# Routing of a PEER layer: candidate sums moved to GpSimd, the choice among them made one head later, and low parts formed by adding DMAs

## The chip, the cores and the metric

The kernel runs on 1 core of one Trainium2 chip. The metric is the device time of one launch in microseconds (us). Engines are named as in the profile: PE is TensorE (matmul), PEld its weight load, DVE is VectorE, ACT is ScalarE, POOL is GpSimd, SP is SyncE. SPq and ACTq are the DMA issues of SP and ACT.

## The reference

One layer of a hybrid backbone runs over 640 tokens (128 of a prompt, 512 latents): a norm and projection, SSD scans and attention side by side, a gated merge, and then a PEER channel mixer. Of this the change touches the routing of PEER alone:

```python
q = (xi @ w_pq).reshape(TOK_BLOCK, PEER_HEADS, 2, PEER_DQ // 2)
s = jnp.einsum('thcd,hckd->thck', q, sub_keys)
top_s, top_i = lax.top_k(s, PEER_TOPK)
cand_s = (top_s[:, :, 0, :, None] + top_s[:, :, 1, None, :]).reshape(...)
cand_i = (top_i[:, :, 0, :, None] * N_KEYS + top_i[:, :, 1, None, :]).reshape(...)
best_s, pos = lax.top_k(cand_s, PEER_TOPK)
idx = jnp.take_along_axis(cand_i, pos, axis=-1)
gate = jax.nn.softmax(best_s, axis=-1)
act = jax.nn.gelu(jnp.einsum('td,thkd->thk', xi, u_tab[idx]))
return jnp.einsum('thk,thkd->td', gate * act, v_tab[idx])
```

There are 8 heads, each with 2 sets of 128 sub-keys; the best 16 of each set are kept, their sums are formed, and the best 16 sums name 16 of 16384 experts.

## The kernel before

All large products are made from float32 split in two: a high part (`w_hi`, written by an ACT copy that rounds, `Stream.hi`, L106) and a low part (`w_lo`, raw minus high, a DVE subtraction in `Stream.lo`, L111). Three matmuls (high x high, high x low, low x high) then stand for one. Weights come as a stream of 1 MB units into two buffers `w_raw`; SP issues each load (`Stream.load`, L98) once the low part that last read the buffer is there. `U_PQ` is the number of the first of the 8 units of `w_pq`, one for each routing head.

The phases follow one another: modulation, token projections, attention, SSD, output projections, mixing (`phase_mix_out`), **routing** (`phase_route`), gates (`phase_gates`), experts. Between routing and gates all five engines meet (`leave`, `enter`).

`phase_route` loops over the 8 heads h. The engines run their own programs, in the order written, and meet by semaphores:

- PE: `queries(h)` (L2163, 96 matmuls into each of `r_psS` and `r_psD`), one `early_hidden(i)` behind the queries, `scores(h)` (L2185, 20 small matmuls), one more `early_hidden` behind the scores. An `early_hidden(i)` is 24 matmuls (L121 to L123, into `r_pu`) that have nothing to do with routing: half of an expert pair's hidden layer, computed ahead to fill PE. There are 16 halves i; head 0 has one, the others two, the last (`LATE`) follows head 7. Each needs a high part `uh` (ACT, L2257) and a low part `ul` (POOL, L2126) of an early weight `ur`, all three in two buffers; `uh` and `ul` lie in `merged_lo`.
- ACT: `copies(h)` of the queries (L2230), `early_gelu` (L2267, which issues the next early load, L2104) and `early_hi` (L2257), `score_copies(h)` (L2238), the high part of the weight unit for head h+2 (L106), again `early_gelu` and `early_hi`, then for head h-1 the bf16 `replicas` of the 16 found names, `r_fr` (L2246), and `gate_exp`, the exponential of the 16 differences `bs` (L2250). `early_gelu` and `gate_exp` each load a table.
- DVE, in `search(h)`: `top16` of the scores (L2314 to L2319), the 4 candidate sums `cand` (L2325), `weights(h-1)` (L2374 to L2376, the softmax's sum and division, from `be`), the cast `r_f` (L2332), the low part of the weight unit (L111), `top16` of the candidates, `bs` (L2337), the arithmetic from positions to names (L2339 to L2350), and the masks `eq` (L2356). After head 7, `look_up(7)` and `weights(7)`.
- POOL: the low parts `ul` (L2126), and `look_up(h)` for heads 0 to 6: masks times replicas (L2137), three halving additions (L2140) and one more into `slots` (L2143).
- SP: the loads.

When `slots` is complete, PE transposes it (L2216), and the gates phase begins.

The lines printed below hold the program.

Of the kernel before, what the change touches and what calls it, by code (L numbers as in the profile page):

```python
# [15 lines left out]
F32 = mybir.dt.float32  # L16
# [55 lines left out]
U_EXP = U_PQ + N_PQ  # L72
N_UNITS = U_EXP + N_EXP

# [12 lines left out]
class Stream:  # L87
# [25 lines left out]

    def ready(self, pe, n):
        pe.wait_ge(self.K.w_lo_done, n + 1)

# [1933 lines left out]
def phase_route(nc, K, ctx):  # L2050
# [11 lines left out]
    v16 = sb("r_v16", [P, NT, 2, TOPK]); i16 = sb("r_i16", [P, NT, 2, TOPK], U32); f16 = sb("r_f16", [P, NT, 2, TOPK], BF16)  # L2062
    NC = 64
    cand = sb("r_cand", [P, NT, NC])
# [5 lines left out]
    eq = sb("r_eq", [P, 2, NT, TOPK, TOPK], BF16)  # L2070
    fr = sb("r_fr", [P, 2, NT, TOPK, TOPK], BF16); f_done = sem("r_f_done"); fr_done = sem("r_fr_done"); bs = sb("r_bs", [P, NT, TOPK]); be = sb("r_be", [P, NT, TOPK])
# [20 lines left out]
    uh_done = sem("r_uh_done"); ul_done = sem("r_ul_done")  # L2092
# [8 lines left out]
    tr_done = sem("r_tr"); ev_done = sem("r_ev")  # L2101

# [5 lines left out]
    @block.sync  # L2108
    def _(sp):
        K.enter(sp)  # L2110
        sp.dma_start(keys[:, :, :], K.keys_t).then_inc(k_in, 16)
        for i in range(2):
            load_early(sp, i)
        for n in range(U_PQ + 3, U_PQ + 3 + PH):
            S.load(sp, n, n % 2)
        K.leave(sp)

    @block.gpsimd
    def _(pool):
        K.enter(pool)  # L2120
        def early_lo(i):
            m = i % 2
            pool.wait_ge(uh_done, i + 1)
            if i >= 2:
                pool.wait_ge(u_mm, i - 1)
            nc.gpsimd.tensor_tensor(ul[m], ur[m][:, :, :], uh[m].bitcast(F32), ALU.subtract).then_inc(ul_done, 1)  # L2126

        made = lambda h: sum(HELD[:h + 1]) + 2
        for i in range(made(0)):
            early_lo(i)  # L2130
        for h in range(LOOKED_UP):
            for i in range(made(h), min(made(h + 1), HALVES)):
                early_lo(i)
# [11 lines left out]
            pool.wait_ge(x_done, h + 1)  # L2145
        K.clear_previous(pool)
# [3 lines left out]
    def _(pe):  # L2150
        K.enter(pe)
        def queries(h, s):
            S.ready(pe, h + U_PQ)
# [35 lines left out]
        def early_hidden(i):  # L2189
            m = i % 2  # L2190
            pe.wait_ge(ul_done, i + 1)
# [29 lines left out]
    def _(act):  # L2221
# [30 lines left out]
        def early_hi(i):  # L2252
# [4 lines left out]
            nc.scalar.activation(uh[m], ur[m][:, :, :], ACT.Copy).then_inc(uh_done, 1)  # L2257

        def early_gelu(i):
            m = i % 2  # L2260
            act.wait_ge(u_mm, i + 1)
            if i + 2 < HALVES:
                act.wait_ge(ul_done, i + 1)
# [10 lines left out]
        for h in range(PH):  # L2274
# [6 lines left out]
            S.hi(act, h + (U_PQ + 2), h % 2)  # L2281
            for i in behind_scores(h):
# [3 lines left out]
            if h:  # L2286
                replicas(h - 1)
                gate_exp(h - 1)
# [12 lines left out]
    def _(dve):  # L2301
# [10 lines left out]
        def top16(rows):  # L2312
# [6 lines left out]
            stage(nc.vector.max_index(index[:, 8:16], best[:, 8:16], values) for values, best, index in rows)  # L2319

        def search(h, s):
            dve.wait_ge(sc_done, 3 * h + 3)
            top16([(sc[s][:, t, c, :], v16[:, t, c, :], i16[:, t, c, :]) for t in range(NT) for c in range(2)])
            for at, a0, na, nb in BLOCKS:
                ins = nc.vector.tensor_tensor(cand[:, :, at:at + na * nb].rearrange("p t (a b) -> p t a b", a=na),  # L2325
                                              v16[:, :, 0, a0:a0 + na].unsqueeze(3).to_broadcast([P, NT, na, nb]),
                                              v16[:, :, 1, 0:nb].unsqueeze(2).to_broadcast([P, NT, na, nb]), ALU.add)
            ins.then_inc(top_done, 1)
            if h:
                weights(h - 1)  # L2330
                dve.wait_ge(fr_done, 2 * h)
            nc.vector.tensor_copy(f16[:, :, :, :], i16[:, :, :, :]).then_inc(f_done, 1)  # L2332
            S.lo(dve, h + U_PQ + 2, h % 2)
            dve.wait_ge(top_done, h + 1)
# [18 lines left out]
            if h:  # L2353
                dve.wait_ge(x_done, h)
# [8 lines left out]

# [723 lines left out]
```

## Time and profile before

| | |
|---|---|
| median of 3 runs | 2640.74 us (2639.67 to 2644.12) |
| the profiled execution: its time | 2645.87 us |
| its span | 2644.1 us |
| mean granted PE clock | 0.969 |
| busy: PE, DVE, ACT, POOL | 92%, 79%, 43%, 32% |
| routing (first queries to last `slots`) | 1216.7 to 1460.8 us of the span |
| DMA share of that stretch | 24 to 38% until 1431.5 us, 9% after it |

The profiled execution is 5.1 us above the median; 1.8 us of its time lie outside the span. Starts are us from the span's start. Busy shares are means over stages with different limits, so the stretch of the change is read by itself: who is idle there, for whom, and what ends last.

### The profile page before, as it was taken

How to read it: one execution, taken by the hardware profiler on the slowest of the kernel's cores; microseconds unless marked ns; L12 is line 12 of the kernel's file. 1: busy time of each engine (PE TensorE's matmuls, PEld its weight loads, DVE VectorE, ACT ScalarE, POOL GpSimd, SP SyncE). 2: the span in 40 equal slices, each digit the busy share in tenths (PEclk: the TensorE clock that was granted, in tenths of full speed). 3: DMA queues.
4: the chain of work that ended last, by engine and by line, in shares of the span. 5: the costliest groups of instructions: out<-in, count | busy, mean ns of one | idle time of the engine just before them, and what ended most of it. 6: DMA issues, size and time to landing. Idle time of an engine off the chain costs nothing.

```text
span 2644.1 us, 38573 instructions
## 1 busy us (share of the span) xinstructions
PE 2438.6 (92%) x14986; PEld 2175.7 (82%) x14986; DVE 2082.8 (79%) x3567; ACT 1139.4 (43%) x1934; POOL 835.4 (32%) x559
## 2 busy tenths in 40 slices
PE   5889999998989978998995897999999999999997
PEld 4778888897878867998995786888888888888886
DVE  3667777733777674545999987999999999999999
ACT  4335565634656654324444682333333333233333
POOL 0000000003555450101464674334343334343431
PEclk9999999999999998999998898999999999999998
DMA  7421121235555555333322579999999999999996
GB/s 307 178 102 69 68 89 69 88 130 170 152 176 165 140 144 177 141 136 115 108 83 71 166 227 417 417 415 416 413 418 416 418 405 416 403 410 417 416 407 249
DMA packets 177671, 642.61 MB, mean 243 GB/s; under 512 B 15600, under 2 KB 84304, under 8 KB 117072
## 3 DMA queue, kind: packets, MB, share of 16 engines
q1 hardware_dynamic: 125680, 341.24, 34.9%
q0 software_dynamic: 36864, 268.45, 24.7%
q10 hardware_dynamic: 14944, 30.44, 4.5%
q8 instruction: 119, 1.95, 0.3%
q14 instruction: 64, 0.52, 0.1%
HBM read 580.23 MB, written 59.72 MB: 242 GB/s over the span
## 4 chain that ended last, share of the span: by engine, by line
PE 70%; DVE 16%; DMA 6%; issue 3%; ACT 3%; POOL 0%; SPq 0%; DVEq 0%; ACTq 0%; PEldq 0%; PEld 0%; POOLq 0%
PE c_pp L896 8%; PE p_py L2690 5%; PE p_py L2692 5%; PE p_py L2691 5%; PE p_pa L2673 4%; PE p_pa L2674 4%; PE p_pa L2675 4%; PE o_ps L1703 4%; PE e_ps L2490 4%; PE s_pg L1420 3%; DMA w_raw<-in_w_stream 3%; PE p_py L2704 3%; PE g_ps L1104 2%; PE a_ps L844 2%; DVE p_uv L2811 1%
## 5 line engine op out<-in xcount | busy, mean ns | idle before, releaser
L2655 POOL DMA_INDIRECT p_uv<-in_uv_rows,merged x256 | 402.1, 1571 | 615.9 <-DVE merged L2828 558.1
L2673 PE MATMUL p_pa<-h2D,w_hi 128*128 128x384 f32 x896 | 318.9, 356 | 20.2 <-DVE w_lo L2782 20.2
L2828 DVE SCALAR_TENSOR_TENSOR merged<-p_uv,p_sw,merged 128x1024 f32<-128x1024 f32 x256 | 328.6, 1284 | 7.8 <-DVE p_sw L2818 0.8
L2811 DVE CUSTOM_DVE_ANT_0 p_uv<-p_uv,merged 128x1024 f32<-128x1024 f32 x256 | 307.9, 1219 | 10.8 <-DMA p_uv<-in_uv_rows,merged 10.7
L2674 PE MATMUL p_pa<-h2D,w_hi 128*128 128x384 f32 x896 | 303.0, 338 | 0.0
L2675 PE MATMUL p_pa<-h2D,w_lo 128*128 128x384 f32 x896 | 303.0, 338 | 0.0
L2724 ACT ACTIVATE w_hi<-w_raw 128x2048 fp32r<-128x2048 f32 x110 | 210.3, 1912 | 153.4 <-PE p_py L2692 77.1
L2782 DVE TENSOR_TENSOR w_lo<-w_raw,w_hi 128x2048 fp32r<-128x2048 f32 x110 | 251.7, 2288 | 25.8 <-ACT w_hi L2724 25.6
L2690 PE MATMUL p_py<-w_hi,p_wh 128*128 128x512 f32 x672 | 265.7, 395 | 1.9 <-DVE w_lo L2782 1.9
L2692 PE MATMUL p_py<-w_hi,p_wl 128*128 128x512 f32 x672 | 265.3, 395 | 0.0
L2691 PE MATMUL p_py<-w_lo,p_wh 128*128 128x512 f32 x672 | 265.1, 394 | 0.0
L111 DVE TENSOR_TENSOR w_lo<-w_raw,w_hi 128x2048 fp32r<-128x2048 f32 x64 | 149.0, 2328 | 78.4 <-ACT w_hi L106 78.3
L2673 PEld LDWEIGHTS p_pa<-h2D,w_hi 128*128 128x128 f32 x896 | 169.9, 190 | 33.0 <-DVE w_lo L2782 23.7
L896 PE MATMUL c_pp<-hT,w_hi 128*128 128x320 f32 x1008 | 193.9, 314 | 0.1
L2674 PEld LDWEIGHTS p_pa<-h2D,w_hi 128*128 128x128 f32 x896 | 169.9, 190 | 9.5 <-issue 9.1
L2675 PEld LDWEIGHTS p_pa<-h2D,w_lo 128*128 128x128 f32 x896 | 169.9, 190 | 0.0
L106 ACT ACTIVATE w_hi<-w_raw 128x2048 fp32r<-128x2048 f32 x64 | 122.6, 1916 | 85.6 <-PEq L1734 56.0
L896 PEld LDWEIGHTS c_pp<-hT,w_hi 128*128 128x128 f32 x1008 | 155.9, 188 | 1.7 <-issue 1.7
L2731 ACT ACTIVATE p_a<-p_pa 128x384 f32<-128x384 f32 x112 | 54.6, 488 | 231.3 <-PE p_pa L2675 231.3
L2690 PEld LDWEIGHTS p_py<-w_hi,p_wh 128*128 128x128 f32 x672 | 125.9, 187 | 31.2 <-DVE w_lo L2782 3.0
L2692 PEld LDWEIGHTS p_py<-w_hi,p_wl 128*128 128x128 f32 x672 | 126.0, 187 | 30.5
L2691 PEld LDWEIGHTS p_py<-w_lo,p_wh 128*128 128x128 f32 x672 | 126.0, 187 | 28.2
(419 smaller groups left out, 5988.4 us busy)
## 6 DMA issues: line engine op xcount, KB each, us to landing
w_raw<-in_w_stream SPq DMA_DIRECT2D x174, 1024.0 KB, 8.9
g_pairs<-e_st SPq DMA_DIRECT2D x5, 4096.0 KB, 16.9
p_g<-g_pairs SPq DMA_DIRECT2D x64, 320.0 KB, 8.5
s_sums<-sum_rows ACTq DMA_DIRECT2D x38, 512.0 KB, 5.3
t_ada<-in_w_ada SPq DMA_DIRECT2D x16, 1024.0 KB, 10.3
xc_dram<-c_xc SPq DMA_DIRECT2D x8, 1284.0 KB, 5.4
p_ve<-in_v_early SPq DMA_DIRECT2D x8, 1024.0 KB, 12.9
r_ur<-in_u_early ACTq DMA_DIRECT2D x14, 512.0 KB, 3.7
```

The costliest lines, as they stand in the source:

```text
L896: mm = nc.tensor.matmul(ps_p[:, h, 0:TH], lhs[:, k, cols], rhs[:, k, h * TH:(h + 1) * TH], start=f, stop=l)
L2655: nc.gpsimd.indirect_dma_start(uv[:, k % RING, :], None, K.uv_rows, bass.IndirectOffsetOnAxis(K.sidx[:, t, c:c + 1], 0)).then_inc(K.gather ...
L2673: nc.tensor.matmul(ps_a[m][:, :], wh[:, k, cols], K.h2D[0][:, k, :], start=k == 0, stop=False)
L2674: nc.tensor.matmul(ps_a[m][:, :], wh[:, k, cols], K.h2D[1][:, k, :], start=False, stop=False)
L2675: mm = nc.tensor.matmul(ps_a[m][:, :], wl[:, k, cols], K.h2D[0][:, k, :], start=False, stop=k == KD - 1)
L2690: nc.tensor.matmul(ps_y[o][:, :], Wh[s][:, c, tc], vh[:, c, dc], start=first and c == 0, stop=False)
L2691: nc.tensor.matmul(ps_y[o][:, :], Wh[s][:, c, tc], vl[:, c, dc], start=False, stop=False)
L2692: mm = nc.tensor.matmul(ps_y[o][:, :], Wl[s][:, c, tc], vh[:, c, dc], start=False, stop=last and c == 1)
L2724: nc.scalar.activation(K.whi[slot][:, :], K.raw[slot][:, :], ACT.Copy).then_inc(K.w_hi_done, 1)
L2782: nc.vector.tensor_tensor(K.wlo[slot][:, :], K.raw[slot][:, :], K.whi[slot][:, :].bitcast(F32), ALU.subtract).then_inc(K.w_lo_done, 1)
L2811: nc.vector.tensor_tensor_reduce(uv[:, b, 0:D], uv[:, b, 0:D], K.hrow[:, t, :], 1.0, 0.0, ALU.mult, ALU.add, sa[:, at:at + 1]).then_inc(do ...
L2828: nc.vector.scalar_tensor_tensor(ys[:, t, :], uv[:, b, D:2 * D], sw[:, at:at + 1], ys[:, t, :], ALU.mult, ALU.add).then_inc(v_done, 1)
```

## The change

DVE keeps the `top16` of the scores and of the candidates, but in another order and with less between them. The candidate sums of heads 0 to 6 are formed by POOL. The choice (`choose(h-1)`) runs on DVE behind `search(h)`, so one head later; for the last heads the order is `search(6)`, `choose(5)`, `choose(6)`, `search(7)`, candidates on DVE, `choose(7)`. The names' values `v16`, the candidates, the masks `eq` and the replicas `fr` get a second buffer (two of them in `K.h32`, which is free in this phase). `gate_exp` on ACT runs for head h-2 at the end of turn h; heads 6 and 7 follow the loop.

All low parts of the phase's later weights are formed in another way: ACT writes minus the high part into the low buffer (`minus_hi`, and a second copy in `early_hi`), and POOL issues a DMA that adds the raw weight from DRAM to it (`add_raw`, `early_lo`). Raw buffers are then free as soon as the high part is made. PE waits for the adding DMA.

```diff
+    def minus_hi(self, act, n, slot):
+        K = self.K
+        act.wait_ge(K.w_hi_done, n + 1)
+        self.nc.scalar.activation(K.wlo[slot][:, :], K.whi[slot][:, :].bitcast(F32), ACT.Copy, scale=-1.0).then_inc(K.w_minus_done, 1)
+
+    def add_raw(self, pool, n, slot):
+        K = self.K
+        pool.wait_ge(K.w_minus_done, n - U_ADDED + 1)
+        self.nc.gpsimd.dma_start(K.wlo[slot][:, :], K.w_stream[n], accum_op=ALU.add).then_inc(K.w_added[slot], 16)
+    def ready_added(self, pe, n):
+        pe.wait_ge(self.K.w_added[n % 2], 16 * ((n - U_ADDED) // 2 + 1))
...
+    def candidates(engine, h):
+        v16, cand = v16s[h % 2], cands[h % 2]
+        for at, a0, na, nb in BLOCKS:
+            ins = engine.tensor_tensor(cand[:, :, at:at + na * nb].rearrange("p t (a b) -> p t a b", a=na),
+                                       v16[:, :, 0, a0:a0 + na].unsqueeze(3).to_broadcast([P, NT, na, nb]),
+                                       v16[:, :, 1, 0:nb].unsqueeze(2).to_broadcast([P, NT, na, nb]), ALU.add)
+        ins.then_inc(cand_done, 1)
... SP
-        for n in range(U_PQ + 3, U_PQ + 3 + PH):
-            S.load(sp, n, n % 2)
+        S.load(sp, U_PQ + 3, (U_PQ + 3) % 2)
+        for n in range(U_PQ + 4, U_PQ + 3 + PH):
+            sp.wait_ge(K.w_hi_done, n - 1)
+            sp.dma_start(K.raw[n % 2][:, :], K.w_stream[n]).then_inc(K.w_loaded[n % 2], 16)
... POOL
-            nc.gpsimd.tensor_tensor(ul[m], ur[m][:, :, :], uh[m].bitcast(F32), ALU.subtract).then_inc(ul_done, 1)
+            pool.wait_ge(um_done, i + 1)
+            nc.gpsimd.dma_start(ul[m].rearrange("p k c -> p (k c)"), K.u_early[i // 2, m], accum_op=ALU.add).then_inc(ul_in[m], 16)
+        def lows(h):
+            for i in behind_queries(h):
+                if i + 2 < HALVES:
+                    early_lo(i + 2)
+            S.add_raw(pool, h + (U_PQ + 2), h % 2)
+            for i in behind_scores(h):
+                if i + 2 < HALVES:
+                    early_lo(i + 2)
+        def pairs_added(h):
+            pool.wait_ge(top_done, h + 1)
+            if h >= 2:
+                pool.wait_ge(sub_done, h - 1)
+            candidates(nc.gpsimd, h)
+        lows(0)
+        for h in range(LOOKED_UP):
+            lows(h + 1)
+            pairs_added(h)
+            if h:
+                look_up(h - 1)
+        look_up(LOOKED_UP - 1)
+        for s in range(2):
+            pool.wait_ge(K.w_added[s], 16 * PH // 2)
+        pool.sem_inc(K.w_lo_done, PH)
... PE
-            pe.wait_ge(ul_done, i + 1)
+            pe.wait_ge(ul_in[m], 16 * (i // 2 + 1))
... ACT, in replicas, early_hi and the loop
-            if h:
-                act.wait_ge(x_mul, h)
+            if h >= 2:
+                act.wait_ge(x_mul, h - 1)
+            act.wait_ge(uh_done, i + 1)
+            nc.scalar.activation(ul[m], uh[m].bitcast(F32), ACT.Copy, scale=-1.0).then_inc(um_done, 1)
             S.hi(act, h + (U_PQ + 2), h % 2)
+            S.minus_hi(act, h + (U_PQ + 2), h % 2)
             if h:
                 replicas(h - 1)
-                gate_exp(h - 1)
+            if h >= 2:
+                gate_exp(h - 2)
+        gate_exp(PH - 2)
... DVE
         def search(h, s):
-            for at, a0, na, nb in BLOCKS:
-                ins = nc.vector.tensor_tensor(...)
-            S.lo(dve, h + U_PQ + 2, h % 2)
+        def choose(h):
+            cand, eq = cands[h % 2], eqs[h % 2]
             if h:
                 weights(h - 1)
+            dve.wait_ge(cand_done, h + 1)
             top16([(cand[:, t], bv[:, t, :], ki[:, 2, t, :]) for t in range(NT)])
...
-        for h in range(PH):
+        for h in range(PH - 1):
             search(h, h % 2)
+            if h:
+                choose(h - 1)
+        choose(PH - 2)
+        search(PH - 1, (PH - 1) % 2)
+        candidates(nc.vector, PH - 1)
+        choose(PH - 1)
         look_up(PH - 1)
         weights(PH - 1)
```

## Rows read from the trace of the kernel before

**Rows 1.** The page's head: span and instructions.

```profile
span 2644.1 us, 38573 instructions
```

**Rows 2.** Chain that ended last, 1210 to 1475 us (start us, us, what).

```profile
1298.07 1.56 DVE r_eq L2356 x2
...
1422.87 0.66 DVE r_bv L2314 x5
...
1431.60 1.95 DVE r_v L2314 x10
...
1443.86 0.70 DVE r_cand L2325 x4
...
1445.48 2.20 DVE w_lo L111
...
1460.57 0.25 DVE r_slots L2376
```

**Rows 3.** Windows: us, busy of PE, PEld, DVE, ACT, POOL, clock, DMA.

```profile
1299.50:1325.00 25.50, 25.50 (x172) 25.50 (x171) 24.85 (x144) 13.57 (x19) 15.82 (x8) 1.00 0.29 100
```

**Rows 4.** ACT in order of time, copies of queries 1 and 7, and turn 7.

```profile
1259.91 0.38 ACT L2230 ACTIVATE r_q<-r_psS 128x256 f32<-128x256 f32 x1 [9.45 <-PE r_psD L2163]
...
1408.29 0.38 ACT L2230 ACTIVATE r_q<-r_psS 128x256 f32<-128x256 f32 x1 [3.71 <-PE r_psD L2163]
...
1412.36 0.34 ACTq L2104 DMA_DIRECT2D r_ur<-in_u_early  x1
...
1415.89 1.06 ACT L2257 ACTIVATE merged_lo<-r_ur 128x1024 fp32r<-128x1024 f32 x1 [1.37 <-DMA r_ur<-in_u_early]
1416.85 1.34 ACT L2238 ACTIVATE r_sc<-r_pk 128x512 f32<-128x512 f32 x3
1418.07 1.92 ACT L106 ACTIVATE w_hi<-w_raw 128x2048 fp32r<-128x2048 f32 x1
1419.87 0.50 ACT L2267 ACTIVATE r_ua<-r_pu 128x384 f32<-128x384 f32 x1
...
1420.83 2.43 ACT L2246 ACTIVATE r_fr<-r_f 128x1280 bf16<-128x1280 bf16 x2 [0.46 <-DVE r_f L2332]
1423.28 1.28 ACT L2250 ACT_TABLE_LOAD   x1
1427.90 0.27 ACT L2250 ACTIVATE r_be<-r_bs 128x80 f32<-128x80 f32 x1 [3.34 <-DVE r_bs L2337]
```

**Rows 5.** DVE and POOL in order of time, around the masks of head 4.

```profile
1373.89 3.78 DVE L2356 TENSOR_TENSOR r_eq<-r_kc,r_names 128x1280 bf16<-128x1280 bf16 x2
1374.24 2.74 POOL L2126 TENSOR_TENSOR merged_lo<-r_ur,merged_lo 128x1024 fp32r<-128x1024 f32 x1 [3.55 <-ACT merged_lo L2257]
```

**Rows 6.** PE in order of time: the scores of head 7.

```profile
1412.16 2.39 PE L2185 MATMUL r_pk<-r_keys,r_q 128*128 128x128 f32 x20
```

**Rows 7.** Groups by form on POOL, 1216 to 1462 us (busy us, mean ns).

```profile
L2137 POOL TENSOR_TENSOR r_eq<-r_eq,r_fr 128x2560 bf16<-128x2560 bf16 x7 | 35.5, 5078 | 14.4 <-DVE r_eq L2356 14.4
...
L2143 POOL TENSOR_TENSOR r_slots<-r_eq 128x160 f32<-128x160 bf16 x7 | 3.7, 524 | 0.5
```

**Rows 8.** The page: POOL's only DMA issues, and landing times of two loads.

```profile
L2655 POOL DMA_INDIRECT p_uv<-in_uv_rows,merged x256 | 402.1, 1571 | 615.9 <-DVE merged L2828 558.1
...
w_raw<-in_w_stream SPq DMA_DIRECT2D x174, 1024.0 KB, 8.9
...
r_ur<-in_u_early ACTq DMA_DIRECT2D x14, 512.0 KB, 3.7
```

**Rows 9.** Chain that ended last, head 0.

```profile
1228.18 8.17 DMA r_ur<-in_u_early
1236.37 1.04 ACT merged_lo L2257
1237.48 1.44 ACT r_q L2230 x4
1239.05 2.47 PE r_pk L2185 x20
```

More of the change, by code:

```diff
@@ L72 @@
 U_EXP = U_PQ + N_PQ
+U_ADDED = U_PQ + 2
 N_UNITS = U_EXP + N_EXP
@@ L2122, in early_lo, with look_up @@
             m = i % 2
-            pool.wait_ge(uh_done, i + 1)
-            if i >= 2:
-                pool.wait_ge(u_mm, i - 1)
-            nc.gpsimd.tensor_tensor(ul[m], ur[m][:, :, :], uh[m].bitcast(F32), ALU.subtract).then_inc(ul_done, 1)
-        made = lambda h: sum(HELD[:h + 1]) + 2
-        for i in range(made(0)):
-            early_lo(i)
-        for h in range(LOOKED_UP):
-            for i in range(made(h), min(made(h + 1), HALVES)):
-                early_lo(i)
+            pool.wait_ge(um_done, i + 1)
+            nc.gpsimd.dma_start(ul[m].rearrange("p k c -> p (k c)"), K.u_early[i // 2, m], accum_op=ALU.add).then_inc(ul_in[m], 16)
+        for i in range(2):
+            early_lo(i)
+        def lows(h):
[11 more added lines that the diff above has]
+            candidates(nc.gpsimd, h)
+        def look_up(h):
+            eq, fr = eqs[h % 2], frs[h % 2]
             pool.wait_ge(x_eq, 2 * h + 2)
@@ L2152, in queries @@
         def queries(h, s):
-            S.ready(pe, h + U_PQ)
+            if h < 2:
+                S.ready(pe, h + U_PQ)
+            else:
+                S.ready_added(pe, h + U_PQ)
             if not (isinstance(h, int) and h == 0):
@@ L2318, in top16 @@
             stage(nc.vector.max(best[:, 8:16], values) for values, best, _ in rows)
-            stage(nc.vector.max_index(index[:, 8:16], best[:, 8:16], values) for values, best, index in rows)
+            last = [nc.vector.max_index(index[:, 8:16], best[:, 8:16], values) for values, best, index in rows]
+            if found is None:
+                stage(last)
+            else:
+                last[-1].then_inc(found, 1)
         def search(h, s):
             dve.wait_ge(sc_done, 3 * h + 3)
-            top16([(sc[s][:, t, c, :], v16[:, t, c, :], i16[:, t, c, :]) for t in range(NT) for c in range(2)])
-            for at, a0, na, nb in BLOCKS:
[L2325 to L2328, printed above, removed]
+            v16 = v16s[s]
+            top16([(sc[s][:, t, c, :], v16[:, t, c, :], i16[:, t, c, :]) for t in range(NT) for c in range(2)], top_done)
+            dve.wait_ge(top_done, h + 1)
+            if h:
+                dve.wait_ge(fr_done, 2 * h)
+            nc.vector.tensor_copy(f16[:, :, :, :], i16[:, :, :, :]).then_inc(f_done, 1)
+        def choose(h):
+            cand, eq = cands[h % 2], eqs[h % 2]
             if h:
                 weights(h - 1)
-                dve.wait_ge(fr_done, 2 * h)
-            nc.vector.tensor_copy(f16[:, :, :, :], i16[:, :, :, :]).then_inc(f_done, 1)
-            S.lo(dve, h + U_PQ + 2, h % 2)
-            dve.wait_ge(top_done, h + 1)
+            dve.wait_ge(cand_done, h + 1)
             top16([(cand[:, t], bv[:, t, :], ki[:, 2, t, :]) for t in range(NT)])
```

25 lines of the change are left out of this document (16 added, 9 removed).

## Prediction

> **What bounds the kernel now.** I read the page first for the span [rows 1]; its shares are means over stages, so I went on to the chain that ended last, cut to the routing stretch. It shows DVE as the engine that ends that stretch: from the second head on, every link is a DVE step, up to the last `slots`, 1460.8 us [rows 2]. The reader is to see the period there: the top-16 search of head 7 starts at 1431.60, the cast and weights lie between 1444.56 and 1445.48, the low part takes 2.20, and from the first maximum over the candidates to the next search are 8.73 (1422.87 to 1431.60) [rows 2]. From the start of the last search to the end are 29.2 us.
>
> The windows are next, because DVE is not alone: in the stretch of one head PE is busy 25.50 of 25.50 us and DVE 24.85 [rows 3]. In ACT's order of time the copies of the queries of head 1 start at 1259.91 and those of head 7 at 1408.29 [rows 4]: 148.4 over 6 heads, 24.7 a head. This is PE's own pace, with no holes. So two engines run nearly abreast, and PE hands over head 7's queries at 1408.3 while DVE begins that head's search only at 1431.6. DVE's lag is what a lighter DVE could win; nothing in the change makes PE's part shorter.
>
> **What the change takes from DVE.** A head loses the low part, 2.2, and the candidate sums, 0.7 (1443.86 to 1444.56, undisturbed). What stays: search and cast 12.3 + 0.25 (the search from 1431.60 to 1443.86), weights 0.7 (the 0.9 ahead of the low part, less the cast), choice 8.7 [rows 2]: 22.0 a head against PE's 24.7. DVE is then paced by PE in the middle, and would catch up. All of it depends on where the last heads are released, so I work out turn 7.
>
> **Turn 7 on ACT.** The new order on DVE is choice 6, search 7, choice 7. `choose(6)` begins with `weights(5)`, which waits for `gate_exp(5)`, and ACT has that as the last step of its turn 7. It is no longer gated by DVE's own data but by everything ACT does in the turn. From the rows of turn 7 [rows 4]: the early load lands at 1415.89; high part 1.06, to 1416.95; the added minus copy has the same shape, 1.06, and waits for the first copy to retire, which I estimate at 0.1 from the gaps between dependent copies: 1418.1. Score copies 1.2 to 1419.3; high part of the unit 1.92 to 1421.2; its minus copy, the same shape, 1.92 and 0.1, to 1423.3; gelu 0.50, replicas 2.43, table 1.28, exponential 0.27: 1427.8. The added copies are 3.2 of this. Before, this step ended at 1420.8 + 2.4 + 1.3 in the shadow of DVE.
>
> From there DVE: weights 0.7, choice 8.7, so the last search would start at 1437.2, before any contention. It started at 1431.60. Behind it all is as before but for the low part: 29.2 - 2.2 = 27.0. This alone gives +5.6 - 2.2 = +3.4. DVE stands idle for this: choice 5 should end near 1418 to 1421 (search 6 can start about 1394.6, its 12.5 and choice 5 with weights, 9.4, give 1416.5; a block as below adds up to 4).
>
> **POOL in turn 7.** Its program has the adding DMA of head 7's turn ahead of the candidates of head 6, so those too wait for the minus copy, 1423.3. The issue of an adding DMA isn't in this trace; the only DMAs that POOL issues are the indirect ones, 1.57 each [rows 8]. I take 1.6 (bounds 0 and 5, the longest thing POOL does elsewhere here [rows 7]). The four sums have 320 elements a partition, twice those of the last addition at 0.52 [rows 7]: some 1.3 to 2. Candidates are there at 1426.5, ahead of DVE's need at 1428.5, so they don't hold. But POOL goes on to `look_up(5)` at once, whose multiplication takes 5.08 [rows 7], to 1431.6. Before, look-ups lay beside searches, which is maxima and indices; now they lie beside weights and choice.
>
> What that costs is in the row pair of head 4's masks: two masks took 3.78 while POOL subtracted from 1374.24 on; an undisturbed pair is 1.56 [rows 2, 5]. DVE stood still until POOL's instruction was over. `weights` ends in a two-input product, reached at 1428.3: it would wait until 1431.6, 3.3 us. Bounds: 0, if that small product isn't held, and 5.1, the whole multiplication. I take 3.3, nearest to the row pair.
>
> The Trainium skill, "SBUF — State Buffer", section "Who interferes with whom", says that a DVE instruction with two SBUF inputs and a GpSimd instruction that reads SBUF exclude each other for a whole instruction, the first to issue winning, and that DVE instructions with one input are not held. The head 4 pair agrees with it (3.78 against 1.56). By this rule the wait is the 3.3; without it the sum would be 3.3 less. It speaks against a change that moves a look-up beside two-input work.
>
> **Head 0.** There PE does wait for ACT: the second early load lands at 1236.37, its high part takes 1.04, and the copies of the queries start at 1237.48, behind which come the scores at 1239.05 [rows 9]. Both high parts get a minus copy ahead of these copies. The first lands 1.1 earlier, so 4 copies in a row end 2.2 later. PE is the bound from here to head 7, so this shift goes through to turn 7. Next, the first early half wants its low part when the scores end, 1241.5 + 2.2 = 1243.7. The first minus copy ends near 1237.4, issue 1.6, and the transfer of 0.5 MB: 3.7 is the median of the same size, 8.2 that of the loads that ran beside others here [rows 8, 9]. It lands between 1242.7 and 1247.2, so PE waits 0 to 3.5 more. I take 0.8: shift 3.0, bounds 2.2 and 5.7.
>
> **The middle heads** I cost at nothing, with this cover. ACT's turn gets 4.1 us of minus copies; counted from the query copies it ends at 1427.8 - 1408.3 = 19.5 in turn 7, and near 23 with the early load and high and minus parts that other turns have, under 24.7. A unit's adding DMA is issued 16 after the query copies and wanted at 35 (PE's next turn less its 14 us of queries). The second early half is tightest: minus copy near 19 to 21, issue 1.6, and PE wants it one half (1412.16 - 1408.0, 4.2 [rows 6]) and the scores, 2.4, into the next turn: at 31.3. That leaves about 9 for a 0.5 MB transfer, which has 1 MB of adding ahead of it on POOL's queue since 16. Loads of 1 MB land in 8.9, of 0.5 MB in 3.7 [rows 8]. POOL has 3 issues, 4.8, the sums, 1.5, and a look-up of 10.7: 17 of 24.7. DVE, with a block of up to 5, takes up to 27 in one head, but a later DVE meets less of the multiplication, so it settles about 2 behind PE.
>
> What falls away: DVE no longer waits in two-input steps for POOL's subtractions (2.2 in the masks of head 4, for one); that is already in its 1431.60.
>
> **Sum.** Last search: 1437.2 + 3.3 + 3.0 = 1443.5, against 1431.6: +11.9. Less the low part 2.2: +9.7. The span becomes 2653.8 from 2644.1, the profiled time 2655.6 from 2645.87. The median is 5.1 under that execution: 2650.4, forecast 2650.5. Nothing behind the last `slots` changes; transposes and gates start that much later.
>
> **Rivals.**
>
> *The adding DMAs are late (slower by more).* If a low part lands 3 to 4 later than the 9 us allow, PE waits in each of heads 1 to 7, as the next early load hangs from the half before. The cycle is then longer than 24.7 in each of some 6 turns: 18 to 24 on top of part of the 9.7, so 2665 to 2675. For it: two reads for each byte written, and a raw load, an early load and two adds all within 8 us of a turn. Against: the rows' transfers leave room for 1.5 MB in 15 us, 100 GB/s. It decides at about 15 us from the unit's issue to the half's landing. The Trainium skill, "Collectives: The Full Stack", section "The bandwidth ceiling: the fold count and why AG ≠ RS ≠ AR", says that a DMA add runs at half the rate of a copy because it reads two sources; no row here shows one. By an estimate from that, twice the 8.9 and 3.7 of copies less what is latency would come near or over the 15, which is why I give this rival its weight.
>
> *The last turn isn't held (faster).* Place: `choose(6)`. If gate and candidates were ready when choice 5 ends, 1417 to 1421, the last search would start at 1427 and the end be at 1454 plus the shift of 3: 4 less than before, 2637. If head 0 shifts nothing either, 2634. It decides at a gate before 1420 or so, 8 us sooner than the rows sum to. For it: DVE's load does fall by 3 a head. Against: the step is behind the score copies of turn 7 in ACT's own order.
>
> *Nothing to be measured.* No block by POOL, and the smallest shift: 1437.2 + 2.2 is 7.8 late, less 2.2: +5.6, 2646.3; with an ACT turn a little shorter than summed, 2643 to 2646. What DVE gains and the held last turn cancel.
>
> **How the numbers follow.** A measurement of this kernel tells about 0.2%, 5.3 us, from no change: 2635.5 to 2646.0. Forecast case, 2646 to 2658: 0.60. Late adds, 2658 to 2685: 0.19. Cancelling: 0.13. Faster: 0.08. So slower 0.79, same 0.13, faster 0.08. The range takes the bounds of the sum (2646.3; and 2655, from a block of 5.1 and a shift of 5.7) and reaches into the neighbours until 2 in 10 are out: 2642 to 2672.
>
> **What would show it.** In the changed profile: query copies 24.7 apart, with head 1's some 3 later than 1259.91; the `be` of head 5 near 1431 as what releases DVE's weights, after an idle DVE of several us; a two-input step of `weights` lasting some 3 us beside POOL's multiplication; the last search near 1443.5 and 27 us behind it. Wrong it would be if PE waits for DMAs into `w_lo` or `merged_lo` in every turn (rival 1), if POOL's DMA issues take above 4 us each so that POOL becomes the bound, or if DVE isn't idle ahead of choice 6 (rival 2).

## The result, and the profile after

The changed kernel takes 2658.17 us (median of 4 runs, 2657.59 to 2660.35) where the kernel before, beside it, takes 2640.2 (4 runs, 2639.02 to 2644.12): ratio 1.0068 [1.0056, 1.008], slower by 18.0 us. The forecast was 2650.5 with a range of 2642 to 2672: slower as forecast and inside the range, but the loss is nearly twice the 9.7 that the terms gave, and a hair above the 2646 to 2658 of the forecast case. Its profiled execution took 2657.67.

```profile
span 2655.9 us, 38588 instructions
```

ACT's copies of the queries show PE's progress, as in [rows 4]: here those of heads 1, 3, 4 and 7, then turn 7, and in turn 3 the issue of the second early load and the high part that waited for it.

```profile
1256.95 0.38 ACT L2282 ACTIVATE r_q<-r_psS 128x256 f32<-128x256 f32 x1 [6.52 <-PE r_psD L2215]
...
1308.27 0.37 ACT L2282 ACTIVATE r_q<-r_psS 128x256 f32<-128x256 f32 x1
...
1319.98 0.36 ACTq L2129 DMA_DIRECT2D r_ur<-in_u_early  x1
...
1330.86 1.06 ACT L2310 ACTIVATE merged_lo<-r_ur 128x1024 fp32r<-128x1024 f32 x1 [8.60 <-DMA r_ur<-in_u_early]
...
1336.82 0.37 ACT L2282 ACTIVATE r_q<-r_psS 128x256 f32<-128x256 f32 x1
...
1414.49 0.36 ACT L2282 ACTIVATE r_q<-r_psS 128x256 f32<-128x256 f32 x1
...
1423.94 1.34 ACT L2290 ACTIVATE r_sc<-r_pk 128x512 f32<-128x512 f32 x3
1425.16 1.92 ACT L107 ACTIVATE w_hi<-w_raw 128x2048 fp32r<-128x2048 f32 x1
1427.11 1.91 ACT L118 ACTIVATE w_lo<-w_hi 128x2048 fp32r<-128x2048 f32 x1
...
1433.60 0.27 ACT L2303 ACTIVATE r_be<-r_bs 128x80 f32<-128x80 f32 x1
```

The chain that ended last in after, to be read beside [rows 2]. The first line is the product in `weights(5)`, the second the start of the last search, the third the last `weights`:

```profile
1434.40 2.11 DVE r_slots L2437
...
1445.63 1.95 DVE r_v L2371 x10
...
1472.40 0.25 DVE r_slots L2437
```

DVE in order of time: ahead of the second search, in the turn of head 3, and at the gate of head 5:

```profile
1268.48 2.04 DVE L2371 MAX8 r_v<-r_sc 128x8 f32<-128x128 f32 x10 [16.66 <-ACT r_sc L2290]
...
1306.88 5.07 DVE L2389 CAST r_f<-r_i 128x160 bf16<-128x160 uint32 x1 [1.38 <-ACT h L2299]
...
1312.35 2.28 DVE L2437 TENSOR_TENSOR r_slots<-r_be,r_sm 128x80 f32<-128x80 f32 x1
...
1433.90 0.24 DVE L2435 TENSOR_REDUCE r_sm<-r_be 128x5 f32<-128x80 f32 x1 [4.19 <-ACT r_be L2303]
1434.40 2.10 DVE L2437 TENSOR_TENSOR r_slots<-r_be,r_sm 128x80 f32<-128x80 f32 x1
```

POOL in order of time, the multiplications beside the cast and beside the last product, and one DMA issue:

```profile
1306.46 5.38 POOL L2175 TENSOR_TENSOR r_eq<-r_eq,r_fr 128x2560 bf16<-128x2560 bf16 x1
...
1322.19 0.87 POOL L123 DMA_DIRECT2D w_lo<-in_w_stream  x1 [3.55 <-ACT w_lo L118]
...
1431.03 5.36 POOL L2175 TENSOR_TENSOR h<-h 128x2560 bf16<-128x2560 bf16 x1
```

The DMA issues of the stretch (median us to landing), and the window of [rows 3], where the DMA share (last but one number) was 0.29:

```profile
merged_lo<-in_u_early POOLq DMA_DIRECT2D x16, 512.0 KB, 6.1
w_lo<-in_w_stream POOLq DMA_DIRECT2D x8, 1024.0 KB, 11.3
r_ur<-in_u_early ACTq DMA_DIRECT2D x14, 512.0 KB, 5.4
```

```profile
1299.50:1325.00 25.50, 25.50 (x172) 25.50 (x171) 23.57 (x106) 16.54 (x20) 14.14 (x12) 1.00 0.74 171
```

In both windows the granted clock of PE is 1.00 (last but two number), its upper level of 2.4 GHz. In other places of after it isn't. PE waits three times for ACT's query copies (us in all, times, longest). Behind the second of these waits, which is 2.57 long and lies ahead of the scores of head 4, the granted clock is lower than ahead of it, and the 20 matmuls of the scores, 2.39 in [rows 6], take longer; so do those of head 6, behind a wait of 2.16:

```profile
PE r_pk L2237 <- ACT r_q L2282: 7.3, 3, 2.6
```

```profile
1332.00:1335.60 3.60, 3.60 (x22) 3.38 (x20) 3.57 (x26) 3.58 (x4) 2.29 (x6) 1.00 0.54 94
1338.28:1341.50 3.22, 3.22 (x15) 3.22 (x16) 3.15 (x4) 2.75 (x3) 3.14 (x2) 0.52 0.52 200
```

```profile
1338.28 4.13 PE r_pk L2237 x20
...
1391.68 3.47 PE r_pk L2237 x20
```

A granted clock of 0.52 is nearly the lower level, 1.2 GHz. In before the clock is 1.00 from the query copies of head 0 to those of head 7.

What the reader is to see next is where the stretch grows. Below, each moment is counted from the stretch's first PE instruction (1216.7 before, 1211.4 after): the query copies of heads 1 and 7, the start of the last search, and the end, where PE's first transpose of `slots` starts.

| us from the start | before | after | longer by |
|---|---|---|---|
| copies of head 1 | 43.2 | 45.6 | 2.4 |
| from there to copies of head 7 | 148.4 | 157.5 | 9.1 |
| from there to the last search | 23.2 | 31.1 | 7.9 |
| from there to the end | 29.4 | 27.2 | -2.2 |
| whole stretch | 244.2 | 261.4 | 17.2 |

The 17.2 are nearly all of the 18.0 between the medians. (The two profiled executions are only 11.8 apart: before's lies 5.1 above its median, and it enters the stretch 5.3 later than after's.) Half is lost in the middle heads, which were costed at nothing.

The starts of the scores show what that half is made of, since it is ahead of them that PE waits. From the scores of head 1 to those of head 7 are 157.2 us in after and 148.4 in before. Of the 8.8 more, 5.1 lie in turns 3 and 5, which end with PE idle for ACT's copies; 3.5 lie in turns 4 and 6, in which PE waits for nothing and runs their first matmuls at the lower clock (26.41 and 26.36 where it needs 24.66); 0.7 lie in turn 2, and before's last turn takes back 0.4. So two fifths of the loss in the middle are clock, lost behind the idle time that ACT's lateness caused. Such an idle time isn't always followed by a lower clock: in e8 below PE is idle for 2.75 ahead of the scores of head 4, and the granted clock stays 1.00. What decides it, no run here shows.

### The profile page after: what moved, and what is told of

It is laid out like the page before. It is cut to its first block, busy times and chain, and to the rows that moved or that the text cites. A ratio compares the mean times of both kernels' runs of the same rounds, so it can differ in the third digit from the quotient of the medians.

```text
span 2655.9 us, 38588 instructions
## 1 busy us (share of the span) xinstructions
PE 2443.4 (92%) x14986; PEld 2180.2 (82%) x14986; DVE 2074.3 (78%) x3531; ACT 1169.1 (44%) x1956; POOL 822.1 (31%) x595
## 4 chain that ended last, share of the span: by engine, by line
PE 73%; DVE 11%; DMA 7%; ACT 4%; issue 4%; POOL 0%; SPq 0%; DVEq 0%; ACTq 0%; PEldq 0%; PEld 0%; POOLq 0%
PE c_pp L910 8%; PE p_py L2758 5%; PE p_py L2760 5%; PE p_py L2759 5%; PE p_pa L2741 4%; PE p_pa L2742 4%; PE p_pa L2743 4%; PE o_ps L1717 4%; PE e_ps L2558 4%; PE s_pg L1434 3%; PE p_py L2772 3%; DMA w_raw<-in_w_stream 2%; PE g_ps L1118 2%; DMA r_ur<-in_u_early 2%; PE a_ps L858 2%
## 5 line engine op out<-in xcount | busy, mean ns | idle before, releaser
L2850 DVE TENSOR_TENSOR w_lo<-w_raw,w_hi 128x2048 fp32r<-128x2048 f32 x110 | 251.7, 2288 | 25.6 <-ACT w_hi L2792 25.4
L112 DVE TENSOR_TENSOR w_lo<-w_raw,w_hi 128x2048 fp32r<-128x2048 f32 x56 | 130.7, 2334 | 77.0 <-ACT w_hi L107 76.9
L2758 PEld LDWEIGHTS p_py<-w_hi,p_wh 128*128 128x128 f32 x672 | 125.9, 187 | 31.1 <-DVE w_lo L2850 3.0
## 6 DMA issues: line engine op xcount, KB each, us to landing
w_lo<-in_w_stream POOLq DMA_DIRECT2D x8, 1024.0 KB, 11.3
```

What stands on the lines that cost most here:

```text
L2758: nc.tensor.matmul(ps_y[o][:, :], Wh[s][:, c, tc], vh[:, c, dc], start=first and c == 0, stop=False)
L2850: nc.vector.tensor_tensor(K.wlo[slot][:, :], K.raw[slot][:, :], K.whi[slot][:, :].bitcast(F32), ALU.subtract).then_inc(K.w_lo_done, 1)
```

## The experiments

Each kernel is the changed one with an edit, of which the main lines are shown. The first four ran together, then four, three and one, each batch with the kernel before beside it. "Copies 7" and "end" count from the stretch's first PE instruction.

| kernel | median us | ratio to before | copies 7 | end |
|---|---|---|---|---|
| e1_tail | 2658.4 | 1.0076 [1.0059, 1.0093] | 203.0 | 261.6 |
| e2_units_dve | 2648.49 | 1.0032 [1.0021, 1.0042] | 192.0 | 252.1 |
| e3_early_pool | 2646.48 | 1.0024 [1.0015, 1.0034] | 191.2 | 249.8 |
| e4_raw_late | 2650.21 | 1.0042 [1.0027, 1.0056] | 195.6 | 254.2 |
| e5_act_order | 2661.3 | 1.0082 [1.0059, 1.0105] | 205.9 | 264.2 |
| e6_sched | 2652.74 | 1.0048 [1.0031, 1.0065] | 191.2 | 258.6 |
| e7_sched_tail2 | 2651.37 | 1.0054 [1.0034, 1.0074] | 191.2 | 251.0 |
| e8_tail2 | 2659.62 | 1.008 [1.0056, 1.0104] | 201.7 | 260.7 |
| e9_undefer | 2644.92 | 1.0024 [1.0008, 1.004] | 202.9 | 248.3 |
| e10_reorder | 2651.89 | 1.0043 [1.0026, 1.006] | 211.7 | 256.6 |
| e11_reorder_dve | 2635.16 | 0.998 [0.997, 0.999] | 191.6 | 240.2 |
| e12_add_first | 2637.11 | 0.9993 [0.9983, 1.0003] | 195.7 | 242.4 |

### The last turn: e1 and e8

```diff
-        choose(PH - 2)
         search(PH - 1, (PH - 1) % 2)
+        choose(PH - 2)
         candidates(nc.vector, PH - 1)
```

> The changed kernel with one thing else: on DVE the last search goes ahead of the choice of head 6. Theory (the last turn is held by ACT's gate of head 5, 19.4 us after the query copies of head 7): the search fills that wait. It starts some 11 us after the query copies, then search 12.5, weights and choice 9.4, sums 0.6, weights and choice 9.4 with some blocking, look-up and weights 4: the last slots come about 48 us after the query copies instead of 58.2. 2648 us, 10 below the changed kernel. Rival (the tail is as long as DVE's work from choice 6 on, whatever the order, as the same instructions are left): within 2 us of 2658.

The last search now starts 15.2 behind the copies of head 7 instead of 31.1, DVE no longer waits for the gate of head 5, and the time is the same. First DVE, then POOL, in order of time:

```profile
1450.54 5.51 DVE L2123 TENSOR_TENSOR r_cand<-r_v 128x120 f32<-128x120 f32 x4
```

```profile
1450.75 5.08 POOL L2175 TENSOR_TENSOR r_eq<-r_eq,r_fr 128x2560 bf16<-128x2560 bf16 x1 [9.72 <-issue]
```

The four small sums of the last head, 0.6 undisturbed, stood beside POOL's look-up of head 6 and were held until it ended: 4.9 lost where 4.19 of idle were won. e8 moves them out of the way:

```diff
         search(PH - 1, (PH - 1) % 2)
+        dve.wait_ge(cand_done, PH - 1)
         candidates(nc.vector, PH - 1)
+        choose(PH - 2)
```

> The changed kernel with DVE's last part in the order search 7, candidates 7, choice 6, choice 7. With the last search merely ahead of choice 6, the idle time of 4.2 us went but the candidate sums took 5.42 us instead of 0.60, as they met POOL's multiplication for head 6, which choice 6 releases. If that collision is what gave the gain back, the sums now take 0.6 and the time is 2653 to 2655, some 4 below the changed kernel; weights 6 still meet POOL. If not, it stays at 2657 to 2659.

The sums are short again (first line, DVE), but the next two-input step, the product in `weights(6)`, takes their place beside the same POOL instruction:

```profile
1443.35 0.69 DVE L2123 TENSOR_TENSOR r_cand<-r_v 128x120 f32<-128x120 f32 x4
...
1453.93 4.84 DVE L2437 TENSOR_TENSOR r_slots<-r_be,r_sm 128x80 f32<-128x80 f32 x1
```

```profile
1453.66 5.01 POOL L2175 TENSOR_TENSOR r_eq<-r_eq,r_fr 128x2560 bf16<-128x2560 bf16 x1 [12.04 <-issue]
```

Both miss the gain that was expected, 10 us and 4 us: the block moves and stays. The gate's 4.19 came free and nothing came sooner, because a block of about the same size took its place. So the gate alone doesn't make the end late; what the end would be without gate and without block, these two runs don't show.

### The middle heads: e2 to e5

e2 forms the units' low parts by DVE again and lets SP issue the raw loads as in before; e3 forms the early low parts by POOL's subtraction again; e4 changes only the time of the raw load; e5 only ACT's order.

```diff
# e2_units_dve
-            S.minus_hi(act, h + (U_PQ + 2), h % 2)
-            S.add_raw(pool, h + (U_PQ + 2), h % 2)
+            S.lo(dve, h + U_PQ + 2, h % 2)
# e3_early_pool
-            nc.gpsimd.dma_start(ul[m]..., K.u_early[i // 2, m], accum_op=ALU.add).then_inc(ul_in[m], 16)
+            nc.gpsimd.tensor_tensor(ul[m], ur[m][:, :, :], uh[m].bitcast(F32), ALU.subtract).then_inc(um_done, 1)
# e4_raw_late
             sp.wait_ge(K.w_hi_done, n - 1)
+            sp.wait_ge(um_done, sum(HELD[:n - U_PQ - 3]) + 2)
# e5_act_order: replicas and gate_exp ahead of the halves behind the scores
```

> The changed kernel with the weight units' low parts back as DVE subtractions behind each search (no minus copy, no adding DMA for them, raw loads released by the low part as before); the early halves keep their adding DMAs. Theory (the 1 MB adding DMA and the earlier raw load crowd ACT's early load, 9 to 11 us instead of 3.7, which makes ACT's turn longer than PE's): early loads land in about 4 us, the query copies of head 7 come some 193.5 us after the first queries instead of 203.1, and the time is near 2649. Rival (ACT's turn is too long by its added copies of the early halves, and PE waits for the halves' adding DMAs): the copies of head 7 stay at 200 or more, time 2655 or above.

> The changed kernel with the early halves' low parts back as POOL subtractions (no minus copies, no adding DMAs for them); the weight units keep theirs. Theory (crowding by the 1 MB add and raw load): early loads behind the scores still land in 8 to 10 us; what is won is head 0's shift (2.4) and 2.2 of ACT's turn, so half or more of the middle's delay stays: 2650 to 2655. Rival (the early halves' own adds and copies are the cause): the query copies of head 7 at 192 to 193 us after the first queries, 2646 or less.

> The changed kernel with each raw load of SP also held until the minus copy of the next early half is done, so that no raw load runs beside the early load behind the scores. If the raw load moved forward is what crowds that load: it lands in 5 us or less and the time is 2649 to 2651. If the 1 MB adding DMA does: it stays at 8 us or more, and the time at 2655 to 2659.

> The changed kernel with ACT's turn in another order: replicas and exponential come ahead of the early half that stands behind the scores. If the delay of the middle heads is ACT's turn, lengthened by standing idle for a slow early load (8.6 us in turn 3) ahead of the replicas, the 4 us of replicas, table and exponential now fill that idle time, the turn falls from 28.6 to about 24.6, and the query copies of head 7 come at 195 to 197 us after the first queries instead of 203.1: 2650 to 2652. If it is PE that waits for the halves' adding DMAs, which come no earlier this way: 203 and 2657 to 2659.

The mechanism is in ACT's rows above. Turn 3 lasts 28.6 (1308.27 to 1336.82) where PE needs 24.7, because ACT sits idle for 8.60 until its plain early load, the one behind the scores, has landed, 10.9 after its issue. In before the same load of turn 3 landed 3.6 after its issue (1319.72), and ACT was idle for 1.73:

```profile
1323.32 1.06 ACT L2257 ACTIVATE merged_lo<-r_ur 128x1024 fp32r<-128x1024 f32 x1 [1.73 <-DMA r_ur<-in_u_early]
```

In the middle heads PE waits only 0.29 for an adding DMA (in turn 2). The other wait of that kind in after, 5.71, is that of the late half behind head 7, which the chain doesn't pass:

```profile
PE r_pu L135 <- DMA merged_lo<-in_u_early: 6.0, 2, 5.7
```

The gaps between the query copies of heads 1 to 7 are 27.1, 24.2, 28.6, 24.0, 29.4 and 24.3: every other turn is long. The early load shares its time with an adding DMA of 1 MB, one of 0.5 MB and the raw load, which SP now issues as soon as the high part is made. How long this load takes to land is the second of three numbers (least, median, most), in after:

```profile
  DMA to landing us min/median/max: 3.6/6.0/10.9
```

and in e4, where the raw load waits until the minus copy of that early half is done:

```profile
  DMA to landing us min/median/max: 3.6/4.2/7.5
```

Holding back the raw load alone brings the copies of head 7 from 203.1 to 195.6, 7.5 of the 11.5, with both kinds of adding DMAs still there. So it is the raw load moved forward that makes the crowd, more than the adding DMAs. In e2, median 4.2 and most 7.0, the copies are at 192.0. In e3 the load stays slow (median 6.2), but ACT's turn is 2.1 shorter without the minus copies and has room for it: 191.2. The 2650 to 2655 expected of e3 were missed; its 2646.48 is nearly what its rival named. From the copies of head 1 on, the loss of 9.1 is 1.3 in e4 and nothing in e2 and e3, and in the middle heads of all three PE waits for no query copies and its clock stays at 1.00. So crowding and ACT's extra copies cost only together; taking away either is nearly enough. e5 missed its 2650 to 2652 and went the wrong way: ACT is idle for early loads nearly as long as in after (61.1 us in all against 64.9), and the halves come later, so that PE now waits for adding DMAs in the middle too. These waits, with us in total, times, longest; the longest is again that of the late half, and 6.3 lie ahead of it:

```profile
PE r_pu L135 <- DMA merged_lo<-in_u_early: 13.4, 7, 7.0
```

### The schedule alone and the DMAs alone: e6, e7 and e9

e6 has the edits of e2 and e3 together, so no adding DMA, and keeps the deferred choice, POOL's sums and the doubled buffers. e7 adds e8's last turn. e9 is the opposite: adding DMAs as in after, but each choice in its own head's turn.

```diff
# e9_undefer
-        for h in range(PH - 1):
+        for h in range(PH):
             search(h, h % 2)
-            if h:
-                choose(h - 1)
-        choose(PH - 2)
-        search(PH - 1, (PH - 1) % 2)
-        candidates(nc.vector, PH - 1)
-        choose(PH - 1)
+            candidates(nc.vector, h)
+            choose(h)
# POOL: look_up(h) in turn h; ACT: gate_exp(h - 1) behind replicas(h - 1)
```

> The new schedule alone: candidates on POOL, choice a head later, second buffers, but all low parts as in the kernel before (DVE subtraction for the units, POOL subtraction for the early halves). Theory: PE keeps its 24.7, query copies of head 7 at 192 after the first queries; ACT's gate of head 5 comes 3.2 earlier than in the changed kernel, 16.2 behind them; DVE carries 24.2 a head and blocks of 2 to 5, so it is late by itself; the last search starts 30 or so behind the copies of head 7 and the end comes 29 later: 2645 to 2649, so about half of the changed kernel's loss is the schedule's. Rival (the loss is the adding DMAs' alone): within 2 us of the kernel before.

> The new schedule alone, low parts as in the kernel before, and DVE's last part in the order search 7, candidates 7, choice 6, choice 7. The last search should start 15 to 18 us behind the query copies of head 7, and the end come 41 behind that: 2641 to 2645, 3 or 4 below the schedule alone; equal to the schedule alone if that has no idle DVE to fill.

> The changed kernel without the deferral: DVE searches, forms the candidates and chooses in the same turn, POOL looks up as in the kernel before, ACT's exponential is that of the head before; both kinds of adding DMAs stay. Theory now held: choosing a head later leaves one more choice (9.4 us) to be done behind the last queries and takes one from under the first, where DVE stands idle; the order at the end doesn't matter. Then the choice of head 6 is done before the last search, which starts 11 to 16 us behind the query copies of head 7, and the end comes 27 to 32 behind that: 40 to 46 us behind the copies instead of 58.2. The middle delay (8 to 9 us) stays. 2641 to 2646. Rival (it is POOL's blocks that make the tail long, in whatever order): 2652 or more.

Against their own kernels before, the schedule alone costs 12.7 us (2652.74 against 2640.04) and the DMAs alone 5.5 (2644.92 against 2639.37). That is 18.2 as a sum; the full change costs 18.0. The intervals are wide (8 to 17 and 2 to 11 us by the ratios), so the split is rough. e6 came out above its 2645 to 2649, e9 inside its 2641 to 2646. e6 reaches the copies of head 7 at before's time (191.2 and 191.6), so all of its loss lies behind them. DVE's wait for scores, and the product in `weights(5)`, ahead of the last search:

```profile
DVE r_v L2362 <- ACT r_sc L2283: 26.7, 3, 13.0
```

```profile
1431.74 4.78 DVE L2429 TENSOR_TENSOR r_slots<-r_be,r_sm 128x80 f32<-128x80 f32 x1
```

Before, DVE waited 16.3 in all for scores, ahead of the first two searches; 3.34 of it ahead of the second, because choice 0 filled the time. In after it is 16.66 there. Here it is 10.4 more in all. DVE is also busy for 3.9 more up to the last search (194.1 against 190.2), and the two together are the 14.4 by which that search starts later in the stretch. The busy time grows although POOL has the candidate sums: these had taken DVE 12.0 up to there, 4.28 once,

```profile
1282.81 4.28 DVE L2325 TENSOR_TENSOR r_cand<-r_v 128x120 f32<-128x120 f32 x4
```

but the products of `weights`, now beside POOL's look-ups, take 10.3 in place of 1.5 (4.78 of it in the row above), the casts 4.1 in place of 1.9, and low parts and small steps make up the rest. One choice, 9.4 long with its weights, is taken from under PE's first turns, where DVE had time, and put behind PE's last queries, where it has none. In e9 DVE waits

```profile
1266.93 2.04 DVE L2366 MAX8 r_v<-r_sc 128x8 f32<-128x128 f32 x10 [6.58 <-ACT r_sc L2287]
```

and the stretch ends 13.1 before that of after although its copies of head 7 come as late (202.9); the medians of the two are 13.3 apart. (e9 also has the candidate sums back on DVE, where they are held for up to 7.84, and POOL's look-ups in another place, so it takes away more than the deferral.) e7's median is 1.4 under e6's, inside what can be told, and far above the 2641 to 2645 expected. The executions of these two spread more than others (e6 2650.09 to 2659.11, and its profiled one is the longest), so whether the product is blocked in each of them stays open; e7's 251.0 against e6's 258.6 is a comparison of a low with a high one.

### Other orders: e10, e11 and e12

All three keep each choice in its turn and put ACT's replicas right behind the query copies, `gate_exp` ahead of the halves behind the scores, and POOL's look-up between its two kinds of low parts, so that it lies beside DVE's searches. e10 has e3's and e4's edits and still adds the units by DMA; e11 has e2's and e3's edits, so no adding DMA; e12 is e10 with the raw load not held back and the unit's DMA issued ahead of the second low part. POOL's loop, in short (shortened, with remarks in place of some program lines):

```diff
-            lows(h + 1)
-            pairs_added(h)
-            if h:
-                look_up(h - 1)
+            early_lo (behind the queries)
+            look_up(h)
+            early_lo (behind the scores)
+            S.add_raw(pool, h + 1 + (U_PQ + 2), (h + 1) % 2)   # e10; e12: ahead of the line above; e11: none
```

> No deferral; only the units' low parts by adding DMAs, the early halves' by POOL subtraction; raw loads held back as in the run that did that alone; ACT makes the replicas right behind the query copies and the exponential ahead of the half behind the scores; POOL looks up ahead of that half's low part, so beside DVE's search. DVE then carries 22.9 a head against PE's 24.7 and meets few blocks: query copies of head 7 at 191 to 193 after the first queries, last search 12 behind them, end 27 later: 231 to 234 after the first queries instead of 244.1 in the kernel before. 2628 to 2632. If the adding DMAs or raw loads still slow ACT's turn: 2636 or more.

> As the run with the new order of ACT and POOL and no deferral, but with the units' low parts by DVE subtraction, so with no adding DMA at all. DVE carries 25.1 a head, without POOL's blocks: 0.4 a head over PE's 24.7, and the last search starts 14 to 16 behind the query copies of head 7 instead of 23.3; with 29.2 behind it the end is at 236: 2633 to 2636. The difference to its partner is what the adding DMAs of the units are worth: 3 to 6 us by this count, 0 if DVE's load isn't what counts.

> As the run of the new order with adding DMAs for the units, but POOL issues the adding DMA straight behind the look-up, ahead of the second early half's subtraction, and raw loads aren't held back. In that run PE waited 16.3 us for the units' adding DMAs, issued last in POOL's turn, and held-back raw loads ran beside the next early load (8 to 10 us). Without both, PE should keep 24.7 a head (query copies of head 7 at 191 to 193 after the first queries), DVE at 22.9 a head is paced by it, the last search starts 12 to 14 behind the copies and the end is 27 behind: 231 to 234 after the first queries, 2628 to 2632. Rival: the adding DMAs cost in any order what they save DVE; then 2635 or above, no better than the same order with DVE subtractions.

e10 missed its 2628 to 2632: the unit's DMA, now issued last, was late for PE, and copies 7 went to 211.7.

```profile
PE r_psS L2221 <- DMA w_lo<-in_w_stream: 16.3, 5, 5.0
```

e11 came as expected: 2635.16 (10 runs, 2630.98 to 2639.72), faster than before by 0.1 to 0.3%, the only kernel of the case whose interval lies below 1. That is 4 to 5 us, at the edge of what a measurement here tells. It has neither the deferral nor POOL's sums nor an adding DMA, so what is left to make the gain is the order of ACT and POOL and the second buffers. Its copies of head 7 stand where before's stood (191.6); the last search starts 19.3 behind them instead of 23.2, and no two-input step is held there. Its chain, starting with the last search:

```profile
1427.02 1.95 DVE r_v L2363 x10
...
1439.28 0.24 DVE r_f L2381
1439.52 2.20 DVE w_lo L112
1441.72 0.60 DVE r_cand L2123 x4
1442.74 0.25 DVE r_slots L2430
```

Cast, sums and weights of this last turn all take their undisturbed times. e12 has no low parts of units on DVE, yet isn't better than e11; it missed its 2628 to 2632 and came out where its rival put it. PE waits 2.9 for the unit's DMA and 6.7 for POOL's subtraction in the stretch, though 5.0 of the latter is for the late half, behind head 7:

```profile
PE r_psS L2220 <- DMA w_lo<-in_w_stream: 2.9, 3, 2.1
...
PE r_pu L135 <- POOL merged_lo L2153: 6.7, 3, 5.0
```

Copies 7 come at 195.7, 4.1 later than in e11. What an adding DMA takes from DVE here, 2.2 a head, is paid again elsewhere. (The two ran in different batches; their ratios, 0.9993 [0.9983, 1.0003] and 0.998 [0.997, 0.999], are close.)

## Why the prediction was right, and where not

- **Head 0**: shift 3.0 forecast, 2.4 measured, but of other parts. The forecast had 2.2 for the minus copies ahead of the query copies and 0.8 for PE's wait for the first low part. In after the query copies of head 0 come only 0.8 later, because the early load landed sooner, and PE doesn't wait for that low part. The other 1.6 are clock: behind a wait of 2.56 for the copies (1.70 in before) the granted clock was 0.66 from 1234.51 to 1239.00, where before kept 1.00. In e9 a wait of 2.54 there left it at 1.00. That 3.0 and 2.4 are near each other is luck.
- **Middle heads**: "I cost at nothing" is the step that failed; it cost 9.1. Within it, ACT's turn was put at "near 23", "under 24.7"; turns 3 and 5 lasted 28.6 and 29.4. The cover was checked for the low parts, that is for PE. The transfer that came late was the ordinary early load, for ACT, whose landing time was left as in before although the change puts three transfers beside it. The window's DMA share going from 0.29 to 0.74 is the sign. The landing time of a copy (3.7, [rows 8]) held at a share of 0.29, not at 0.74. The second thing missing is what PE's idle time costs beyond itself: 3.5 us at the lower clock, as the scores show above. Rival 1 named adding DMAs that PE waits for in every turn; in after PE waits 0.3 in place of its 18 to 24. e5 and e10 show that this wait exists, 6.3 ahead of the late half and 16.3, when the order leaves less room. 2658.17 lies in the band that was given to rival 1, without its mechanism.
- **DVE's load**: it was to fall by 2.9 a head, with one block of 3.3 to pay. Up to the last search DVE is busy 185.1 against 190.2, so 5 less in all where 7 heads would give 20: three casts took 5.07, 4.69 and 5.03, and six of the products in `weights` 2.10 to 2.28 each. In after this had no effect on the end, since DVE was idle ahead of the gate of head 5 even so.
- **Last turn**: the gate of head 5 was forecast to end 19.5 behind the copies of head 7; it ended 19.4 behind. DVE was idle ahead of it for 4.19. Counted from the copies, DVE was to reach `weights`' product at 20.0 and POOL's multiplication to end at 23.3; measured are 19.9 and 21.9. The product took 2.10 where 0.24 is its own time: held for 1.9, not 3.3. Altogether the last search came 7.9 later behind the copies, 8.9 forecast.
- **The reason given for it** was too narrow, though. e1 takes the gate's wait away and wins nothing, e9 takes the deferral away (and more, see there) and wins 13.1. The gate is the last of several things that a choice behind the last queries meets. e6 has no added copies on ACT and its last search comes later still behind the copies (38.0), though DVE waits for no gate there: it lost 9.2 ahead of its second search and carries the low parts again. That rival 2 would have failed with an early gate too is argued from this, not shown.
- **Behind the last search**: -2.2 forecast, -2.2 measured.
- **POOL's DMA issue**: 0.87 each, 1.6 taken, inside the bounds of 0 and 5. Without effect.

The terms sum to 2.4 + 9.1 + 7.9 - 2.2 = 17.2, against 3.0 + 0 + 8.9 - 2.2 = 9.7. The range held because it reached into rival 1, so that the width and not the sum covers the result.

Two-input steps of 0.24 to 0.6 took 5.51, 4.84, 4.78 and 2.10 beside a POOL instruction, each ending with it or shortly behind it. The rule of the Trainium skill ("SBUF — State Buffer", "Who interferes with whom") on two SBUF inputs agrees with these. An adding DMA landed in 6.1 against 3.7 for a copy of 0.5 MB, and in 11.3 against 4.9 for 1 MB (before's median in this stretch), factors of 1.6 and 2.3; with the raw load held back (e4) the 1 MB took 9.0, a factor of 1.8. The Trainium skill, "Collectives: The Full Stack", "The bandwidth ceiling: the fold count and why AG ≠ RS ≠ AR", puts a ReduceScatter, whose add reads two sources, at half the rate of an AllGather, which copies; it says so of a ring of cores, and the factors here agree roughly.

## What to carry to other kernels

Moving a stage one iteration later takes it from under the first iteration and puts it behind the last; where two engines run abreast, as here, that can cost its full length, whatever it frees in between (13 us here for a step of 9.4 and the blocks it met). When a change adds or moves transfers, ask first which ordinary load lies beside them and which engine waits for that; here its median went from 3.7 to 6.0 and its longest time to 10.9. When PE gets a wait that it didn't have, read the granted clock behind it too. Of a held DVE step, look for the next two-input step behind it before moving it: the block moved along with the order, and what took it from the two-input steps was to put POOL's long instruction beside searches.

## What the hardware showed unexpectedly

- A DVE cast with a single SBUF input (uint32 to bfloat16, 128x160) took 5.07 us in the turn of head 3, beside a POOL multiplication from 1306.46 on, and 0.24 undisturbed; its mean over the 8 casts in after is 2.03, and in e11 six of the 8 took 1.07 to 2.12. The prediction's sentence on one-input instructions didn't hold for it. The Trainium skill, "SBUF — State Buffer", "Who interferes with whom", excepts the two-port modes from that sentence and says that copies and casts can enter them and then contend, which fits. Which of these modes it ran in, no run here shows. The maxima, index searches and replacements of `top16` kept their times beside POOL (276 to 286 ns in after, 276 to 284 in before).
- A 1 MB raw load issued at the same moment, among adding DMAs, slows a plain load: the early load of turn 3 took 10.9 us to land. The most in the middle heads before was 5.9, and beside the same adding DMAs with the raw load held back (e4) no early load took above 7.5.
- PE's granted clock fell to 0.52 behind an idle time of 2.57 us that followed a busy stretch at 1.00, and the turn behind it took 1.75 longer; in e8 an idle time of 2.75 at the same place was followed by 1.00.
